# Two weight passes instead of three for the 64 sample rows of a two-layer decoder step

## The diff under test

For the sample tile the upper and the lower part of the features lie side by side as one stationary operand of 128 columns. It takes two passes, with the weights' lower part and with their upper part; rows 0 to 63 of the bank then hold the product of the features' upper part, rows 64 to 127 that of their lower part, and VectorE sums the two halves. (The product lo x lo, left out before, is now part of the sum.) The prompt tiles keep three passes. `gate_up` still runs three passes over moving features; it only stores its result in the new layout.

```diff
+def stacked_passes(pe, out, stack, rhs, start, stop):
+    pe.matmul(out, stack, rhs[1], start=start, stop=False)
+    return pe.matmul(out, stack, rhs[0], start=False, stop=stop)
+
+def token_passes(pe, out, t, lhs, rhs, start, stop):
+    return (three_passes if t < PT else stacked_passes)(pe, out, lhs, rhs, start, stop)
...
+            if t == PT:                     # NormToFeatures.out_lo
+                dve.tensor_tensor(below, src, hi.bitcast(F32), ALU.subtract)
             dve.tensor_tensor(lo, src, hi.bitcast(F32), ALU.subtract).then_inc(self.S["out_dve"], 1)
...
+def feat_lhs(K, c, t):
+    if t == PT:
+        return K.feat_hi[:, c, SEQ:WIDE]
+    cols = slice(t * P, (t + 1) * P)
+    return K.feat_hi[:, c, cols], K.feat_lo[:, c, cols]
...
+                            if x == PT:     # project, ScalarE, before the square
+                                act.wait_ge(S["whole"], b + 1)
...
+            def join(i):                    # project, VectorE
+                it = info[i]
+                ps = K.ps[:, i % 6, 0:it.p.width]
+                dve.wait_ge(S["multiplied"], i + 1)
+                if i // NT:
+                    dve.wait_ge(S["whole"], i // NT)
+                dve.tensor_copy(lower[:, 0:it.p.width], ps[SAMP:2 * SAMP, :]).then_inc(S["lower_out"], 1)
+                dve.wait_ge(S["lower_out"], i // NT + 1)
+                dve.tensor_tensor(ps[0:SAMP, :], ps[0:SAMP, :], lower[:, 0:it.p.width], ALU.add)\
+                   .then_inc(S["whole"], 1)
...
                         splits(dve, W.lo, i)
+                        if x == PT:
+                            join(i)
                         if p.norm is not None:
                             mean(i)
...
+                dve.tensor_tensor(K.feat_hi[:, :, TOK:WIDE], K.att[:, :, SEQ:TOK], K.feat_hi[:, :, SEQ:TOK].bitcast(F32),
+                                  ALU.subtract).then_inc(lo_ok, 1)      # add_product, split
...
-                dve.tensor_tensor(dst, dst, K.ps[0:n, item % 8, :], ALU.add).then_inc(added, 1)
+                if t == PT:                 # add_product, VectorE
+                    dve.tensor_tensor(dst, dst, K.ps[0:SAMP, item % 8, :], ALU.add).then_inc(upper, 1)
+                    dve.wait_ge(upper, half + 1)
+                    dve.tensor_tensor(dst, dst, K.ps[SAMP:2 * SAMP, item % 8, :], ALU.add).then_inc(added, 1)
+                else:
+                    dve.tensor_tensor(dst, dst, K.ps[:, item % 8, :], ALU.add).then_inc(added, 1)
...
-                dve.tensor_tensor(at(act_lo, n), prod[:, x, :, :], at(act_hi, n).bitcast(F32), ALU.subtract)\
-                   .then_inc(S["chunk_ok"], 1)
+                dve.tensor_tensor(at(act_hi, n, WIDE, TOK, SAMP), flat(x)[:, SEQ:TOK],
+                                  at(act_hi, n, WIDE, SEQ, SAMP).bitcast(F32), ALU.subtract)
+                dve.tensor_tensor(at(act_lo, n, SEQ, 0, SEQ), flat(x)[:, 0:SEQ],
+                                  at(act_hi, n, WIDE, 0, SEQ).bitcast(F32), ALU.subtract).then_inc(S["chunk_ok"], 1)
```

More of the change, by code:

```diff
@@ L23 @@
 TOK = SEQ + SAMP
+WIDE = TOK + SAMP
 PT = SEQ // P
@@ L311, in pieces @@
             hi, lo = (x[:, 4 * half:4 * half + 4, t * P:t * P + n] for x in (self.K.feat_hi, self.K.feat_lo))
-            yield u, src, hi, lo
+            yield u, src, hi, lo, self.K.feat_hi[:, 4 * half:4 * half + 4, TOK:WIDE]
     def out_hi(self, act, t):
-        for u, src, hi, _ in self.pieces(t):
+        for u, src, hi, _, _ in self.pieces(t):
             act.wait_ge(self.S["turned"], u + 1)
@@ L319, in out_lo @@
     def out_lo(self, dve, t):
-        for u, src, hi, lo in self.pieces(t):
+        for u, src, hi, lo, below in self.pieces(t):
             dve.wait_ge(self.S["out_act"], u + 1)
             dve.wait_ge(self.S["turned"], u + 1)
+            if t == PT:
+                dve.tensor_tensor(below, src, hi.bitcast(F32), ALU.subtract)
             dve.tensor_tensor(lo, src, hi.bitcast(F32), ALU.subtract).then_inc(self.S["out_dve"], 1)
@@ L419, in project @@
     names = ("multiplied", "squared", "mean_ok", "rstd_ok", "gained", "psum_free", "roped", "turned",
-             "turned_out", "copied", "chain", "copies_stored", "passed")
+             "turned_out", "copied", "chain", "copies_stored", "passed", "lower_out", "whole")
     S = {n: K.sem(f"{tag}_{n}") for n in names}
@@ L476, in project @@
         res = sb("res", [P, 3, BANK])
+        lower = sb("lower", [SAMP, BANK])
         block = mem.enter_context(nc.Block())
@@ L520, in _ @@
                         for k, c in enumerate(chunks):
[L521 to L524, removed]
+                            ins = token_passes(pe, K.ps[:, i % MAIN, 0:p.width], t, feat_lhs(K, c, t),
+                                               (hi[:, k, :], lo[:, k, :]), c == 0, c == KC - 1)
                         if last:
@@ L636, in leave_psum @@
                 dve.wait_ge(S["multiplied"], i + 1)
+                if it.t == PT:
+                    dve.wait_ge(S["whole"], i // NT + 1)
                 if p.copies:
@@ L1416, in add_product @@
     W = K.weights
-    multiplied, added, passed = (K.sem(f"{tag}_{x}") for x in ("multiplied", "added", "passed"))
+    multiplied, added, passed, upper = (K.sem(f"{tag}_{x}") for x in ("multiplied", "added", "passed", "upper_added"))
     hi_ok, lo_ok = (K.sem(f"{tag}_{x}") for x in ("hi_ok", "lo_ok")) if split else (None, None)
@@ L1453, in _ @@
                     for t in range(NT):
-                        n, item = rows_of(t), half * NT + t
+                        item = half * NT + t
                         if item >= 8 and chunks[0] == first:
@@ L1459, in _ @@
                                 pe.wait_ge(lo_ok, c + 1)
-                            ins = three_passes(pe, K.ps[0:n, item % 8, :], lhs_at(c, t), (hi[:, i, :], lo[:, i, :]),
+                            elif split and item == PT:
+                                pe.wait_ge(lo_ok, KC + 1)
+                            ins = token_passes(pe, K.ps[:, item % 8, :], t, lhs_at(c, t), (hi[:, i, :], lo[:, i, :]),
                                                c == first, c == last)
@@ L1475, in _ @@
                 for c in range(KC):
-                    act.activation(K.feat_hi[:, c, :], K.att[:, c, :], ACT.Copy).then_inc(hi_ok, 1)
+                    act.activation(K.feat_hi[:, c, 0:TOK], K.att[:, c, :], ACT.Copy).then_inc(hi_ok, 1)
             if late is not None:
@@ L1500, in _ @@
                     dve.wait_ge(hi_ok, c + 1)
-                    dve.tensor_tensor(K.feat_lo[:, c, :], K.att[:, c, :], K.feat_hi[:, c, :].bitcast(F32),
+                    dve.tensor_tensor(K.feat_lo[:, c, 0:SEQ], K.att[:, c, 0:SEQ], K.feat_hi[:, c, 0:SEQ].bitcast(F32),
                                       ALU.subtract).then_inc(lo_ok, 1)
+                dve.tensor_tensor(K.feat_hi[:, :, TOK:WIDE], K.att[:, :, SEQ:TOK], K.feat_hi[:, :, SEQ:TOK].bitcast(F32),
+                                  ALU.subtract).then_inc(lo_ok, 1)
             if late is not None:
@@ L1507, in add @@
                 half, t = divmod(item, NT)
-                n = rows_of(t)
-                dst = K.resid[0:n, t, half * BANK:(half + 1) * BANK]
+                dst = K.resid[0:rows_of(t), t, half * BANK:(half + 1) * BANK]
                 dve.wait_ge(multiplied, item + 1)
-                dve.tensor_tensor(dst, dst, K.ps[0:n, item % 8, :], ALU.add).then_inc(added, 1)
+                if t == PT:
[4 more added lines that the diff above has]
+                    dve.tensor_tensor(dst, dst, K.ps[:, item % 8, :], ALU.add).then_inc(added, 1)
             for tile, _ in tiles[0][:-1]:
@@ L1557, in every_chunk, with at, flat @@
                 step(n, n % 2, None)
-        def at(buf, n):
-            start = ds(n * TOK, TOK) if not isinstance(n, int) else slice(n * TOK, (n + 1) * TOK)
-            return buf[:, start].rearrange("p (f n) -> p f n", f=2)
+        def at(buf, n, stride, first, count):
+            start = n * stride + first
+            return buf[:, ds(start, count) if not isinstance(n, int) else slice(start, start + count)]
+        def flat(x):
+            return prod[:, x, :, :].rearrange("p f n -> p (f n)")
         @block.sync
@@ L1595, in step @@
                 act.wait_ge(S["up_ok"], n + 3)
-                act.activation(at(act_hi, n), prod[:, x, :, :], ACT.Copy).then_inc(S["hi_ok"], 1)
+                act.activation(at(act_hi, n, WIDE, 0, TOK), flat(x), ACT.Copy).then_inc(S["hi_ok"], 1)
             if late is not None:
@@ L1907, in ffn @@
         with ExitStack() as mem:
-            act_hi, act_lo = (mem.enter_context(nc.sbuf_tensor(f"{tag}_act_{x}", [P, FH * TOK], F32R)) for x in ("hi", "lo"))
+            act_hi, act_lo = (mem.enter_context(nc.sbuf_tensor(f"{tag}_act_{x}", [P, FH * n], F32R))
+                              for x, n in (("hi", WIDE), ("lo", SEQ)))
             def lhs(c, t):
-                cols = slice(c * TOK + t * P, c * TOK + t * P + rows_of(t))
```

(12 more changed lines are left out.)

## The computation

```python
def layer0_prompt(h, ...):          # layer0_sample and layer 1 alike
    qa, ka, va, fa, qb, kb, vb = split_cols(h @ w_in0, L0_WIDTHS)
...
yp = yp + mp @ w_out0               # ys, ms: the 64 sample rows
yp = yp + swiglu(yp, ffn_norm0, w_gate0, w_up0, w_down0)

def swiglu(x, g, w_gate, w_up, w_down):
    h = rms_norm(x, g)
    return (jax.nn.silu(h @ w_gate) * (h @ w_up)) @ w_down
```

## Where the time went without the edit

| | us |
|---|---|
| median of 3 runs | 2204.3 |
| the profiled execution's own time | 2200.98 |
| its span | 2199.2 |
| TensorE matmul busy | 1872.7 (85%) |
| TensorE weight load busy | 1458.9 (66%) |
| VectorE busy | 989.4 (45%) |
| ScalarE busy | 567.1 (26%) |
| GpSimd busy | 133.2 (6%) |
| mean granted TensorE clock | 0.907 of full speed |

### Profiler output for the unedited kernel

How to read it: one execution, slowest core, us unless ns; L and a number is a source line. 1 busy time by engine, 2 the same in 40 slices (tenths; PEclk the granted TensorE clock), 3 DMA queues, 4 the chain that set the end, 5 groups by cost and what they waited for, 6 DMA issues and landing times. The chain is left out here.

```text
span 2199.2 us, 30874 instructions
## 1 busy us (share of the span) xinstructions
PE 1872.7 (85%) x11790; PEld 1458.9 (66%) x11790; DVE 989.4 (45%) x1686; ACT 567.1 (26%) x1051; POOL 133.2 (6%) x111
## 2 busy tenths in 40 slices
PE   5987678488889999999988868476688999999999
PEld 4765345255458997899767634243445799879986
DVE  3346267654434232222245567999443423132222
ACT  3322135233313221122132222233122322112211
POOL 1423003000000000000001320000000000000000
PEclk9998779799989999999989865688788999999999
DMA  4221100599822222232214300000354222223221
GB/s 164 89 91 48 48 6 1 206 362 354 310 79 65 76 77 68 79 94 77 77 46 117 79 0 5 6 1 1 103 157 121 63 77 77 72 77 91 77 72 58
DMA packets 176366, 201.57 MB, mean 92 GB/s; under 512 B 21386, under 2 KB 130762, under 8 KB 176266
## 3 DMA queue, kind: packets, MB, share of 16 engines
q1 hardware_dynamic: 171226, 193.95, 27.8%
q10 hardware_dynamic: 4960, 6.05, 0.8%
q0 software_dynamic: 80, 0.26, 0.0%
HBM read 191.01 MB, written 9.22 MB: 91 GB/s over the span
## 5 line engine op out<-in xcount | busy, mean ns | idle before, releaser
L206 PE MATMUL ps<-feat_lo,w_hi 128*128 128x288 f32 (+1 forms) x1424 | 422.9, 297 | 15.2 <-PEq L468 9.0
L188 DVE TENSOR_TENSOR w_lo<-w_raw,w_hi 128x2048 fp32r<-128x2048 f32 x97 | 222.4, 2293 | 466.3 <-ACT w_hi L182 466.3
L208 PE MATMUL ps<-feat_hi,w_hi 128*128 128x288 f32 (+1 forms) x1424 | 422.8, 297 | 0.0
L207 PE MATMUL ps<-feat_hi,w_lo 128*128 128x288 f32 (+1 forms) x1424 | 422.5, 297 | 0.0
L182 ACT ACTIVATE w_hi<-w_raw 128x2048 fp32r<-128x2048 f32 x97 | 185.5, 1913 | 445.9 <-PE ps L208 416.0
L206 PEld LDWEIGHTS ps<-feat_lo,w_hi 128*128 128x128 f32 (+1 forms) x1424 | 268.1, 188 | 18.1 <-issue 9.5
L207 PEld LDWEIGHTS ps<-feat_hi,w_lo 128*128 128x128 f32 (+1 forms) x1424 | 268.0, 188 | 1.1
L208 PEld LDWEIGHTS ps<-feat_hi,w_hi 128*128 128x128 f32 (+1 forms) x1424 | 268.0, 188 | 1.1
L206 PE MATMUL ps<-w_lo,feat_hi 128*128 128x512 f32 (+2 forms) x560 | 228.8, 409 | 15.0 <-DVE feat_lo L1501 9.5
L207 PE MATMUL ps<-w_hi,feat_lo 128*128 128x512 f32 (+2 forms) x560 | 223.4, 399 | 0.0
L208 PE MATMUL ps<-w_hi,feat_hi 128*128 128x512 f32 (+2 forms) x560 | 222.3, 397 | 0.0
(11 more groups left out here) (243 smaller groups left out, 2287.7 us busy)
## 6 DMA issues: line engine op xcount, KB each, us to landing
s_kslot<-in_cache_l_k_dram SPq DMA_DIRECT2D x64, 512.0 KB, 7.2
s_vslot<-in_cache_l_v_dram SPq DMA_DIRECT2D x64, 512.0 KB, 7.4
w_raw<-in_w_gate_dram SPq DMA_DIRECT2D x44, 512.0 KB, 4.0
w_raw<-in_w_up_dram SPq DMA_DIRECT2D x44, 512.0 KB, 5.2
w_raw<-in_w_in_dram SPq DMA_DIRECT2D x18, 1024.0 KB, 5.4
w_raw<-in_w_down_dram SPq DMA_DIRECT2D x16, 1024.0 KB, 5.0
s_kslot<-in_cache_l_k_dram SPq DMA_DIRECT2D x64, 128.0 KB, 2.1
s_vslot<-in_cache_l_v_dram SPq DMA_DIRECT2D x64, 128.0 KB, 2.6
```

What stands on the lines that cost most here:

```text
L188: dve.tensor_tensor(self.K.w_lo[:, n % 2, :], self.K.w_raw[:, n % 2, :], self.K.w_hi[:, n % 2, :].bitcast(F32), ALU.subtract).then_inc(sel ...
L206: pe.matmul(out, lhs[0], rhs[1], start=start, stop=False)
L207: pe.matmul(out, lhs[1], rhs[0], start=False, stop=False)
L208: return pe.matmul(out, lhs[0], rhs[0], start=False, stop=stop)
```

## Measured

Run time stayed within half a per cent, down by 0.45%.

The kernel takes 2192.66 us (median of 11 runs, 2185.76 to 2201.18) against 2204.3 us before: a ratio of 0.9955 with a 95% interval of 0.9937 to 0.9973. It became faster, by less than a third of the 37 us that were forecast, and outside the range of 2157 to 2180 us.

What follows compares the result with a forecast made beforehand. The prediction took TensorE to bound the kernel where the change acts: 2204.3 us, less 47 us (46 us of matmuls, 1 us of steps at a lower clock), plus about 10 us given back, makes 2167 us, range 2157 to 2180.

Steps and rivals of the forecast that it cites:

- the join of the projections: Two projections end with a copy and an add in place of none, about 2 x 1.4 us given back.
- the bound of the input projections: Projections: TensorE bounds them, with 12.6 us idle ahead of the 171.5 us of the first pass.
- matmuls left out come off the end: Projections, output and down products: 200 matmuls fewer at 0.232 us each shorten the kernel by 46 us.
- The rival: Each projection part: ScalarE's square waits for VectorE's join, TensorE waits some 5 us in each of 10; about 2210 us; slower 0.03.
- The price of a matmul: Sample-row matmuls: each costs the step between starts, 0.23 us, not its mean duration of 0.39 to 0.42 us.
- What was given back: Tails, projection ends and small subtractions together: about 10 us added to the time.
- tails: Ends of six products: a second VectorE add, the last one taking 0.68 us uncovered, lengthens them by 4 us.
- the ends of the projections: Ends of two projections: a copy and an add in place of none, about 2 x 1.4 us.
- small subtractions: Norms and feed-forward chunks: small extra subtractions, estimated at 3 us in all where exposed.

## Review

### Why the prediction was wrong

**The step that failed.** VectorE has to sum the two halves of the sample rows' product with a copy and an add, the join. The prediction's sum set the join of the projections at 2.8 us, at their two ends, and at nothing in their other parts (a part is one block of up to 512 output columns for all row tiles; there are ten). This term failed: with the join left out the kernel took 2172.7 us in place of 2192.7 us, so the join cost 20.0 us. The two ends themselves grew by 3.7 us; the rest was lost inside the projections.

The term was small because the prediction took TensorE for the bound of the input projections, as almost nothing stands idle ahead of their matmuls. The 12.6 us that it read are of a group that holds the output products too, and 9.5 us of them end on those products' own split. The trace of the kernel before has 55.1 us of idle time of TensorE in the projections (43.0 us between their first and last product matmul, 12.1 us behind), only it stands in another group: ahead of the transposes that TensorE does for the preceding row tiles, between the matmuls. These wait for the chain of square, mean, root and gain on ScalarE, VectorE and GpSimd, and 51.1 of the 55.1 us end on the rotation that VectorE does last in six of the parts. The projections were bound by TensorE and this chain in turn: layer 0's took 209.3 us, where 720 matmuls in steps of 0.2325 us are 167 us. That matmuls left out come off the end did hold where nothing was added to the chain: with the join left out the two projections took 326.0 us after 345.5 us, 19.5 us less for 18.6 us of matmuls.

**The main cause.** The join stands on that chain. It comes behind the split of the weights' lower part, and ScalarE may square the sample rows only after it, so at the end of the first part the way from ScalarE's split to the reduction of the squares went from 4.65 to 7.08 us (and is 4.85 us with the join ahead of the split), while TensorE saves 8 x 0.2325 = 1.9 us in a part. Idle time ahead of the transposes rose from 55.1 to 69.0 us, TensorE's mean granted clock in layer 0's projection fell from 0.95 to 0.90 (0.94 with the join left out), and the two projections together took 345.2 us after 345.5 us, for 18.6 us of matmuls less. With the join left out the kernel took 2172.7 us and the idle time was 54.6 us; with the same join moved ahead of the split it took 2174.8 us and the idle time was 55.0 us; with the projections back at three passes and no join it took 2191.2 us, no different from two. So about 18 us were lost to the place of the join (2192.7 - 2174.8) and at most some 2 us to its work, of the 25.7 us by which the forecast of 2167 us missed.

**The rival had it.** The prediction named the wait of ScalarE for the join as the strongest way to the other side and then gave it some 5 us in each of the ten parts, a total of about 2210 us (its own figures give 2167 + 50 = 2217 us). The join did hold TensorE up, but ahead of the transposes, and not by late weights or banks, as the idle time ahead of the product matmuls stayed at 12.5 us after 12.6 us. And it did so by less: 13.9 us more idle time over ten parts are 1.4 us in each. It cancelled the projections' gain and no more.

**What was right.** The price of a matmul is the step from start to start, 0.23 us, not its duration of 0.40 us, and a pass with a full operand of 128 columns costs the same as one with 64: the output products fell by 7.8 us for 32 matmuls, which by the step are 7.4 us. The Trainium skill, "Trainium Kernel Development and Optimization", section "Performance Expectations", calls matmul busy time a bad metric for how close a kernel is to roofline, because matmuls are pipelined. The trace agrees: 0.40 us of duration in steps of 0.23 us.

**What was given back.** About 10 us were set down for tails, the ends of the projections and small subtractions; the stops between the stages grew by 11.7 us. That term was sized well.

**What was left out.** Nothing was set down for the clock behind a longer stop. The four down products became 15.7 us shorter, where 88 matmuls are 20.5 us by the step, at a granted clock of 0.96 after 0.98, and the second gate and up stage of each layer, in which TensorE has the same matmuls, grew from 140.2 to 141.7 us. With one of the two residual adds of the sample rows left out the stop ahead of it was 1.57 us in place of 2.33 us, the clock 1.00 in place of 0.99 and the stage again 140.2 us; the kernel as a whole took 2191.5 us, so no gain is shown there. The Trainium skill, "TensorE: Matmul & The Clock Gate", section "Part 1: The HAM clock gate", says that half rate is the default and that activity releases the throttle; the trace agrees in that the clock fell behind the stop of 2.33 us and not behind that of 1.57 us. Without that add the two down products behind these stages were back at 0.98 and about 1.0 us shorter; the other two stayed at 0.96, and why is open.

### What to carry to other kernels

Whether an engine bounds a stage is read from its idle time over the whole stage (here 43.0 us in the two projections), not from the idle time ahead of one group: an engine that works in order can stand still ahead of a small side task between its large ones. Work that is moved from one engine to another should be laid into a stretch in which the other already waits; ten joins of about 1.4 us each cost about 20 us behind a long instruction, with a third engine waiting for their result, and at most some 2 us ahead of it. A gain on an engine that waits for others in turn must be priced against the chain it waits for, part by part.

### What the runs showed of the hardware

A stop of TensorE of 2.30 to 2.33 us between two dense stages was followed by a stage 1.5 us longer at a granted clock of 0.99, in both layers of all four kernels with the second residual add in place; with a stop of 1.57 or 1.58 us, in the kernel before and with that add left out, the clock stayed at 1.00. A float32r matmul with 512 moving columns takes steps of 0.23 us whether 64 or 128 columns are stationary, and its weight load of 0.19 us for 128 columns stays hidden.
